# Head of an input projection: two x loads held behind the V weight casts, and identity products on the idle TensorE

## The edit

SyncE waits, after the loads of x tiles 0 and 1, for three of the four casts of V's weights before it issues the loads of x tile 2 and of all after it. Those three casts have a semaphore of their own, the fourth keeps the old one, and `values(0)` waits for both. TensorE runs `keep_awake`: products of the identity with itself (128 columns each) into columns 512 to 639 of `pb`, which nothing reads; 64 ahead of the first turned tile, 16 after it and 16 after the second.

```diff
+                s_winv = sem("a_winv")
...
                     load_x(0)
                     e.dma_start(out=gmix[:], in_=gmix_d.partition_broadcast(128)).then_inc(s_gm, 16)
                     load_x(1)
+                    e.wait_ge(s_winv, 48)
                     load_x(2)
                     load_x(3)
...
+                    for a in range(4):
+                        e.dma_start(out=win_sb[:, a, :, 1024:1536], in_=wsrc[:, a, :, 1024:1536]).then_inc(s_winv if a < 3 else s_win[2], 16)
+
                     def cast_win(q, c0):
                         for a in range(4):
                             e.dma_start(out=win_sb[:, a, :, c0:c0 + 512], in_=wsrc[:, a, :, c0:c0 + 512]).then_inc(s_win[q], 16)
 
-                    cast_win(2, 1024)
...
                         if t == 0:
-                            e.wait_ge(s_win[2], 64)
+                            e.wait_ge(s_winv, 48)
+                            e.wait_ge(s_win[2], 16)
...
                     e.wait_ge(s_ident, 1)
+                    def keep_awake(times):
+                        for _ in range(times):
+                            e.matmul(pb[:, 512:640], lhsT=ident[:], rhs=ident[:], start=True, stop=True)
+
+                    keep_awake(64)
                     turn(0)
+                    keep_awake(16)
                     turn(1)
+                    keep_awake(16)
                     turn(2)
                     values(0)
                     values(1)
```

## The program it belongs to

```python
h = rmsnorm(x, g_mix[l])                 # (B, 4096, 1024)
z = h @ w_in[l]                          # (1024, 2048)
q = z[..., :512]; k = z[..., 512:1024]   # differential attention, 4 heads
v = z[..., 1024:1536]
u = z[..., 1536:]                        # Fourier mixing
...                                      # attention, FFT mixing, output projection
up = centred_dwconv(h @ w_up[l], w_conv[l], b_conv[l])
x = x + (jax.nn.silu(gate) * val) @ w_down[l]
return rmsnorm(x, g_final)
```

## The kernel as it stood

| | before |
|---|---|
| time, median of 3 runs | 2347.2 us (2342.56 to 2348.1) |
| profiled execution | 2349.02 us |
| span of the slowest core (core 3) | 2347.5 us |
| spans of the 8 cores | 2330.9 to 2347.5 us |
| TensorE busy | 2275.3 us (97%) |
| ScalarE busy | 1524.8 us (65%) |
| VectorE busy | 1300.2 us (55%) |
| mean granted TensorE clock | 0.992 of full (core 3) |

### Profiler output for the unedited kernel

The page is one execution under the profiler, slowest core; times in us unless marked ns, Lnnn a source line. Parts: engine busy times, 40 slices in busy tenths (PEclk is TensorE's granted clock), DMA queues, the critical chain, the costliest instruction groups (busy, mean ns, idle before and its releaser), DMA issues. The chain is left out here.

```text
span 2347.5 us, 50137 instructions; the slowest of 8 cores (2330.9 to 2347.5 us)
## 1 busy us (share of the span) xinstructions
PE 2275.3 (97%) x20344; PEld 1587.0 (68%) x20344; DVE 1300.2 (55%) x1949; ACT 1524.8 (65%) x1894; POOL 334.3 (14%) x334
## 2 busy tenths in 40 slices
PE   6999899999999999999998999999999999999998
PEld 3444567777777777777775776858586776858584
DVE  5875144333444343455643765848485766748484
ACT  5543589999999999999996543525253443525252
POOL 2000000000000000000000221313132221313131
PEclk9999999999999999999999999999999999999999
DMA  9564452333333111422311734434253434334251
GB/s 185 145 150 108 62 48 38 46 49 45 46 49 46 42 40 33 87 62 60 66 47 50 229 104 143 132 106 164 82 171 98 155 111 143 128 114 161 62 169 45
DMA packets 197604, 224.27 MB, mean 96 GB/s; under 512 B 131152, under 2 KB 156368, under 8 KB 195920
## 3 DMA queue, kind: packets, MB, share of 16 engines
q1 hardware_dynamic: 146320, 197.46, 28.7%
q0 software_dynamic: 51056, 23.60, 8.6%
HBM read 199.78 MB, written 48.76 MB: 106 GB/s over the span
## 5 line engine op out<-in xcount | busy, mean ns | idle before, releaser
L767 ACT ACTIVATE Eb<-p 128x1024 bf16<-128x1024 f32 x1024 | 969.9, 1034 | 35.8 <-PE p L681 18.3
L705 PEld LDWEIGHTS p<-VA,Eb 128*128 128x128 bf16 x8192 | 547.4, 98 | 229.4 <-issue 11.1
L705 PE MATMUL p<-VA,Eb 128*128 128x129 bf16 x8192 | 642.4, 221 | 4.4 <-ACT Eb L767 0.3
L1080 PE MATMUL p<-mixT,wup 128*128 128x257 bf16 x5632 | 627.8, 275 | 11.1 <-DMA wup<-wup_s 4.6
L1080 PEld LDWEIGHTS p<-mixT,wup 128*128 128x128 bf16 x5632 | 553.9, 98 | 85.4 <-issue 13.1
L1110 ACT ACTIVATE tgv<-p,wcv 128x512 f32<-128x512 f32 x352 | 273.5, 777 | 253.7 <-PE p L1080 253.7
L1163 DVE SCALAR_TENSOR_TENSOR tgv<-p,wcv,tgv 128x512 f32<-128x512 f32 x352 | 264.0, 750 | 93.5 <-ACT tgv L1110 93.5
L1053 PE MATMUL p<-Wdn,aT 128*128 128x512 bf16 x1408 | 308.5, 379 | 0.0
L1024 POOL TENSOR_TENSOR aT<-tgv 128x512 bf16<-128x512 f32 x176 | 223.8, 1272 | 423.7 <-DVE tgv L1164 423.7
L1164 DVE SCALAR_TENSOR_TENSOR tgv<-p,wcv,tgv 128x512 f32<-128x512 f32 x352 | 264.3, 751 | 12.5
L1053 PEld LDWEIGHTS p<-Wdn,aT 128*128 128x128 bf16 x1408 | 137.7, 98 | 166.0
(11 more groups left out here) (174 smaller groups left out, 1844.2 us busy)
## 6 DMA issues: line engine op xcount, KB each, us to landing
wup<-wup_s SPq DMA_DIRECT2D x176, 512.0 KB, 3.4
xt<-x SPq DMA_DIRECT2D x32, 512.0 KB, 4.2
wup_s<-w_up POOLq DMA_DIRECT2D x16, 704.0 KB, 10.7
xA<-x SPq DMA_DIRECT2D x20, 512.0 KB, 4.4
y<-xA SPq DMA_DIRECT2D x20, 512.0 KB, 2.7
QB<-q_s SPq DMA_DIRECT2D x128, 64.0 KB, 2.3
y_s<-Yb SPq DMA_DIRECT2D x64, 128.0 KB, 1.7
xA<-y_s SPq DMA_DIRECT2D x16, 512.0 KB, 7.1
```

Of the source, the lines that this page charges most:

```text
L705: ins = e.matmul(bank(n, g)[:, k * 129:(k + 1) * 129], lhsT=Eb[:, si % NE, c, j * 128:(j + 1) * 128], rhs=VA[:, kt, h, :], start=(kt == 0 ...
L767: ins = e.activation(out=Eb[:, si % NE, :, :].rearrange("p c n -> p (c n)"), in_=ps[:, 0:1024], func=AF.Exp, scale=0.125)
L1080: ins = e.matmul(pp[:, 255 + half * 257:512 + half * 257], lhsT=wup[n % NW][:, gv, kc, :], rhs=mixF[:, kc * MP + col:kc * MP + col + 257], ...
```

## On the chip

Run time stayed within half a per cent, up by 0.48%.

The change makes the kernel slower: 2357.8 us median against 2347.2 us, ratio 1.0048 with a 95% interval of 1.0037 to 1.0059, which is 11 us. Some executions of every kernel here are some per cent longer, with a lower granted clock on the cores of one die, and all ratios compare the others. The profiled execution spans 2356.3 us on its slowest core (core 3, as before), and the mean of the eight spans went from 2337.5 to 2350.8 us.

What follows compares the result with a forecast made beforehand. The DMA queues were taken to bound the kernel where the change acts. Projections starting 1 to 4 us later, with little absorbed behind them, summed to +3 us of 2347: predicted 2350 us, range 2344 to 2356.

Steps and rivals of the forecast that it cites:

- The three casts: Head of the kernel: they were to land at an estimated 13 to 15 us, only then letting tile 2 be issued.
- Tile 2: Head: issued after three casts, 4 to 7 us more, arriving near 19 us; V's first products near 23.5 instead of 21.62.
- Tile 4: Gates the last V products and first projections: some 4 to 6 us later than 26.21 us, about 3 us of slack.
- The forecast for the projections: First projections: start 1 to 4 us later, with TensorE nearly full behind them and its 3.2 us wait absorbing little.
- The strongest slower case in the prediction: Head: GpSimd's queue alone leaves DMA engines unfilled, casts land near 18 us, tile 4 comes 10 us late, time 2355 us.
- a gain of 2.3 us at best: V's first 16 products: identity products could at best save 16 x 380 ns less 16 x 236 ns; low clock expected.

## Looking back

### Why the prediction was wrong

The forecast was no measurable difference, +3 us, 2344 to 2356 us at the outside; the kernel became 11 us slower (2357.8 us, ratio 1.0048, 1.0037 to 1.0059). The loss has two causes of about equal size, and they add. The held x loads make the first projections late: with them alone the ratio was 1.0027. The identity products shift the place at which TensorE needs its next packet of instructions, and it stalls in attention: with them alone the ratio was 1.0024.

**The first cause, the hold: right mechanism, wrong size.** The prediction said that the x loads come later, that tile 4 gates the last V products and the first projections, and that nothing behind absorbs the delay. All of that was measured. With the hold moved behind tile 2 (2356.5 us, ratio 1.0044), V's first products started 1.7 us earlier than before the change on the mean of the cores, and the projections still 6.7 us later, because tile 4 was as late as ever. And the wait of 3.2 us on VectorE came back unchanged, 11.26 us later. The terms were mis-sized:

- The three casts were to land at 13 to 15 us. SyncE waited for them until 17 us on the slowest core (14.9 us) and until about 16 us on the mean (waits of 12.4 to 14.9 us). The prediction gave the casts the bandwidth that the held loads give up. But from 10 to 20 us on the slowest core the DMA engines, full in both kernels, moved 1.98 MB before and 1.38 MB after: the cast queue carried 0.97 MB in 66.7% of the sixteen engines' time before, 1.20 MB in 101.3% after, while SyncE's queue, x tiles for the most part, moved 1.01 MB in 41.2%. From those numbers the engines write 0.145 MB of cast per us of all engines before and 0.118 after, and 0.245 MB of x: a byte written by a cast takes 1.7 to 2.1 times the engines' time. The profile counts a cast by what it writes (256 KB a piece), and it reads twice as much, float32; by bytes read the rates would be 0.29 and 0.24, an estimate, and about those of x.
- Tile 2 was to land 4 to 7 us after its issue, near 19 us, and V's first products to start near 23.5 us. It took over 9 (issued at 17, squared at 26.81 us on the slowest core), because twelve more casts were queued by then, and V's first products started at 31.20 us. With those twelve held back until tile 4 was there, tile 2 came at 20.9 us instead of 25.3 on the mean, tile 4 at 26.6 instead of 35.3, and projections at 40.4 instead of 45.0 us. The rest of the delay, 3.4 us, then went with tile 2, V's first products being 2.6 us later than before the change, and on three cores with a wait for weights of 1.1 to 2.4 us.
- Tile 4 was to come 4 to 6 us later and to have 3 us of slack. On the slowest core it came 12.5 us later (26.21 to 38.73). The slack was there (tile 4's variance followed its square by 4.1 us before and by 1.3 us after), but half of it was spent again: the last eight V products took 3.38 us at the low clock instead of 1.89. So the projections came 11.25 us later (36.11 to 47.36). The mean of the cores is 7.6 us for tile 4 and 8.0 for the projections. The forecast for the projections was 1 to 4.

The strongest slower case in the prediction, that GpSimd's queue alone does not fill the DMA engines, was not what happened. They were full (share 1.01 and 1.14 in the two stretches from 10 to 20 us); what they were filled with moved fewer bytes. That its figures, tile 4 10 us late and 2355 us, lie nearer to the measured ones is luck: it has no second cause in it, and its first is another.

**The second cause, the identity products: missed.** The prediction said that they run in idle time and that the clock is low again by the time of V's products. Both are so: the first eight of V's products came 0.43 us apart after the change on the slowest core, as in the kernel before, and with the products alone projections started 0.7 us from where they did. So they were put at nothing, but for a gain of 2.3 us at best. What that left out is that an instruction has a place in the program. TensorE's instructions arrive by DMA, 16384 bytes a packet, and 164 such packets serve about 42000 TensorE instructions in the trace of the kernel before, about 256 each. Where TensorE ran dry in the first block of attention it did so after its 3003rd instruction, in the kernel before and in the changed one alike. With 192 instructions more ahead of it, that place lies earlier in the first block of attention. TensorE passes instruction 2747, 256 before the dry place, and the packet it needs starts to move 8.1 us after that on the mean of the cores in the kernel before, 13.7 us in the changed one; 256 instructions last 11 to 12 us there. The difference goes with the cast of the MLP weights, which starts with attention: its first packet moves 10.9 us before instruction 2747 in the kernel before and 2.1 us before it in the changed one. The mean stall went from 0.8 to 5.1 us, and behind a long one the clock was low (on the core with the gap of 8.27 us granted 0.50 and 0.58 from 290 to 300 us, pairs of score products at 1.06 us for 0.60). Attention grew by 4.4 us.

Two runs show that it is this and not the products' own cost. With 128 products and no hold, 256 instructions more, the ratio was 1.0003 (0.9994 to 1.0012), and the short gaps came after instruction 3259. With the changed kernel as it is, but the casts of the MLP weights issued one block later, the mean stall was 0.6 us and the ratio 1.0027, what the hold costs alone. So what delays the packet is that cast, which moves in packets of 256 bytes, where the packet is needed just after it has begun. The loads of the convolution's weights in 4-byte packets, the first suspect, were not it: without them 4.2 us of stall stayed. That the packet is asked for when the 256 instructions ahead of it begin is read from the landings and not seen itself.

The Trainium skill, "Runtime: NRT & Kernel Launch", section "Instruction fetch mechanics", states that the instruction stream is refilled in 16 KiB blocks of 256 instructions while the current one executes, and that crossing a boundary is mostly hidden. The trace agrees with the size and the count; hidden it was not in this block, where the longest gap of the changed kernel was 8.27 us.

What stays open: the MLP stage was 1.5 us longer in the profiled execution of the changed kernel. Over all the kernels that ran it lay between 1028.7 and 1032.8 us on the mean of the cores, in no order that follows the head, and no run here tells what moves it. How the cast holds the instruction packet is open too: on the core with the gap of 8.27 us the DMA share was only 0.18 and 0.19 from 280 to 290 us, as a mean of sixteen engines, while the packet did not come; it came at 292.6 us, when the share was 1.07.

### What to carry to other kernels

Delaying one queue in favour of another pays only if the favoured bytes move as cheaply as the delayed ones; for a cast, look at the bytes written and the bytes read. Read MB per share of the engines for each queue, and follow the delay to the last tile that gates the next stage, with what is already queued behind the favoured transfers. Instructions put into idle time are not free where the engine's stream runs close to its supply: look for gaps "issue" in the middle of a group of products, and count the instructions ahead of them. If a gap moves with the count and vanishes when 256 are added, the place is the cause and not the instructions, and the small-packet transfers that begin in that stretch are what to move, one kind at a time: here one of two mattered.

### What the runs showed of the hardware

- TensorE's instructions come in packets of 16384 bytes, 164 packets for about 42000 instructions, 256 each. 256 added instructions left the boundary in the first block of attention where it was in the work and cost nothing (ratio 1.0003); 192 moved it and cost 6 us in a kernel of 2347 us (ratio 1.0024).
- The instruction packet started to move 13.7 us after the previous stretch of 256 instructions began where the cast of 256-byte packets had begun 2.1 us before that, 8.1 us after it where the cast had begun 10.9 us before, and 8.4 us with that cast gone (6.9 with the 4-byte loads gone too), each on the mean of the cores.
- Identity products did not keep TensorE's products fast for long, and not on every core. On core 1 of the changed kernel the two turned tiles beside them took 0.61 us each where they had taken 1.01 us before the change, on core 3 they took 1.01 us still. On core 3 the V products started 12 us after the last of them and again came 0.43 us apart, with the granted clock at 0.50, the lower level of 1.2 GHz.
